# Making the SSM output kernel Y per pair of groups on POOL, inside pass 1, in place of one block of work on DVE

## The chip, the cores and the metric

The kernel runs on the 8 cores of one Trainium2 chip. Each core takes half a prompt sequence (1024 of 2048 tokens, with a look at what precedes them) and 16 of the 128 sample sequences; the cores don't talk to each other. A time is the device time in microseconds of the slowest core. The engines of a core are named as the profile names them: PE (matmul), DVE (vector), ACT (scalar), POOL (GpSimd) and SP (which issues DMAs).

## The reference

One layer of a decoder: a combined projection `u = x @ w_in`, a pooling mixer on one half of the channels, a state-space mixer (S5) on the other half, output projection, three layer norms, cross-attention over 256 memory tokens, and a gated feed-forward with a short convolution. Only the state-space mixer matters here. It has 64 groups of 16 channels, each with 64 complex states:

```python
lam_bar = jnp.exp(lam * dt)
b_bar = ((lam_bar - 1.0) / lam)[:, :, None] * lax.complex(b_re, b_im)
bu = jnp.einsum('gnc,btgc->btgn', b_bar, uf)
bu = bu.at[:, 0].add(lam_bar[None] * h0)
_, h = lax.associative_scan(_ssm_combine, (a, bu), axis=1)      # a is lam_bar at every step
y = jnp.real(jnp.einsum('gcn,btgn->btgc', c, h)) + d_skip * uf
z = gelu(y);  out = z * sigmoid(z @ w_glu + b_glu)
```

## The kernel before

The scan over time is done in blocks of 16 tokens. Within a block the mixer is a matrix product; between blocks runs a recurrence of 128 steps. The program is one stream of operations with named tiles. A small framework (`FW`) gives each operation waits on those whose tiles it reads or overwrites, on its own engine too (only PE's operations don't wait for PE); `retire(old, new)` makes the first use of a new name wait for the last uses of older names in the same memory. Each engine runs its operations in the order of the program. In order:

- `phase1` and `phase2`: the projections and the pooling mixer.
- `phase3_tables`: DVE and ACT make the powers of `lam_bar`, `PWre` and `PWim` (128 partitions x 32 pairs of groups x 33 powers; two groups of 64 states fill the 128 partitions, so 64 groups are 32 pairs), then small tables (`sm_BBre`, `sm_ncim`, ...). POOL makes X (powers times b_bar, twelve operations of 128x2048 with T2 and T3 as scratch; line 565). DVE makes Y (powers times c, real and negated imaginary part: in four parts of eight pairs, for each of the two a product, a product and a difference, 24 operations of 128x2176 with T0 and T1 as scratch; lines 566 to 578). POOL then copies COEF and L16 out of the powers, twelve operations of 128x32.
- `phase3_main`, pass 1: POOL clears two UT tiles and a part of SP. SP lies where T0 to T3 lie, so `fw.retire(["T0", "T1", "T2", "T3"], ["SP"])` makes that clearing wait for the last use of all four. Then comes a loop over 64 groups. `p1_stageA(g)` makes, for even groups, D4 on POOL (128x512, for a pair, two tiles in turn), multiplies X by D4 on PE, and transposes the inputs on PE; ACT and DVE in turn evacuate. `p1_stageB(g)` multiplies the two and, for odd groups, copies the pair's result to SP. Stage A of group g+1 is issued ahead of stage B of group g. Pass 1 does not read Y.
- The scan: 128 steps of three small DVE operations (TW, TT, CUR), each step followed by a copy into SP on POOL. It begins when all of SP is there. Behind it come the state of the sample sequences (`cmul`, with scratch TQ, in memory that lay under small tables) and the conversion of SP to bf16 (SBF) on ACT.
- Pass 2 (`p2_stageA`, `p2_stageB`): reads X, Y and SBF and makes the output; Y is read here for the first time.
- `phase3_glu`, `phase4` (output projection, norm), `phase5` (attention), `phase6` (feed-forward). Every one of them depends on the one before.

Nearly all elementwise operations are recorded by one helper, so L86 (and L190 to L192 for copies) is their line in every row; the names of the tiles tell them apart. YimN is the tile of `Yim`.

Of the kernel before, what the change touches and what calls it, by code (L numbers as in the profile page):

```python
# [6 lines left out]
F32 = mybir.dt.float32  # L7
BF16 = mybir.dt.bfloat16
AF = mybir.ActivationFunctionType
ALU = mybir.AluOpType  # L10
# [8 lines left out]
CH = 16  # L19
# [187 lines left out]
OFF_BT = 70656 + 35328  # L207
# [243 lines left out]
class KernSSM:  # L451
# [10 lines left out]
    def phase3_tables(self):  # L462
        fw = self.fw
# [11 lines left out]
        T = [self.sb("T%d" % i, [128, 2176], F32, OFF_SP + i * 8704) for i in range(4)]  # L475
        BTX = OFF_BT + 17664
        sm = {}
# [9 lines left out]
        PWre = self.PWre = self.misc("PWre", [128, 32, 33], F32)  # L487
        PWim = self.PWim = self.misc("PWim", [128, 32, 33], F32)
# [8 lines left out]
        Yre = self.Yre = self.sb("Yre", [128, 32, 17, CH], BF16, OFF_AT)  # L497
        Yim = self.Yim = self.sb("YimN", [128, 32, 17, CH], BF16, OFF_AT + 17408)
# [5 lines left out]
        e = "dve"  # L504
        S = lambda n: ["sm_" + n]
# [19 lines left out]
        fw.op("act", "activation", r=["T3"], w=["T3"], out=A[3], in_=A[3], func=AF.Sin, scale=TWO_PI_LO)  # L525
        self.tt(e, PWre, A[1], A[3], ALU.mult, ["T1", "T3"], ["PWre"])
        PW = ["PWre", "PWim"]
        p1re, p1im = PWre[:, :, 17], PWim[:, :, 17]
        self.tt(e, sm["den"], sm["lre"], sm["lre"], ALU.mult, S("lre"), S("den"))
        self.tt(e, sm["nre"], sm["lim"], sm["lim"], ALU.mult, S("lim"), S("nre"))  # L530
        self.tt(e, sm["den"], sm["den"], sm["nre"], ALU.add, S("den") + S("nre"), S("den"))
        fw.op(e, "reciprocal", r=S("den"), w=S("den"), out=sm["den"], in_=sm["den"])
        self.ts(e, sm["nre"], p1re, -1.0, ALU.add, PW + S("den"), S("nre"))
        self.tt(e, sm["kre"], sm["nre"], sm["lre"], ALU.mult, S("nre") + S("lre"), S("kre"))
        self.tt(e, sm["dt"], p1im, sm["lim"], ALU.mult, PW + S("lim") + S("a"), S("dt"))
        self.tt(e, sm["kre"], sm["kre"], sm["dt"], ALU.add, S("kre") + S("dt"), S("kre"))
        self.tt(e, sm["kre"], sm["kre"], sm["den"], ALU.mult, S("kre") + S("den"), S("kre"))
        self.tt(e, sm["kim"], p1im, sm["lre"], ALU.mult, PW + S("lre"), S("kim"))
        self.tt(e, sm["dt"], sm["nre"], sm["lim"], ALU.mult, S("nre") + S("lim") + S("kre"), S("dt"))
# [4 lines left out]
        t2 = T[1][:, 0:512].rearrange("p (g c) -> p g c", c=CH)  # L544
        self.tt(e, t1, bc_c(sm["kre"]), sm["bre"], ALU.mult, S("kre") + S("bre") + PW, ["T0"])
        self.tt(e, t2, bc_c(sm["kim"]), sm["bim"], ALU.mult, S("kim") + S("bim") + PW, ["T1"])
        self.tt(e, sm["BBre"], t1, t2, ALU.subtract, ["T0", "T1"], S("BBre"))
# [4 lines left out]
        for h in range(2):  # L552
            gs = slice(16 * h, 16 * h + 16)
            v1 = T[2][:, 0:2048].rearrange("p (g s c) -> p g s c", s=8, c=CH)
            v2 = T[3][:, 0:2048].rearrange("p (g s c) -> p g s c", s=8, c=CH)
# [3 lines left out]
            bbim = sm["BBim"][:, gs, :].unsqueeze(2).to_broadcast([128, 16, 8, CH])  # L559
            rr = PW + S("BBre") + S("BBim")  # L560
            for (o_, x1, y1, x2, y2, op) in ((Xre, npre, bbre, npim, bbim, ALU.subtract),
# [1 line left out]
                self.tt("pool", v1, x1, y1, ALU.mult, rr + ["X"], ["T2"])  # L563
                self.tt("pool", v2, x2, y2, ALU.mult, rr + ["X"], ["T3"])
                self.tt("pool", o_[:, gs], v1, v2, op, ["T2", "T3"], ["X"])
        for h in range(4):
            gs = slice(8 * h, 8 * h + 8)
            v1 = T[0][:, 0:2176].rearrange("p (g s c) -> p g s c", s=17, c=CH)
            v2 = T[1][:, 0:2176].rearrange("p (g s c) -> p g s c", s=17, c=CH)
            ppre = PWre[:, gs, 16:33].unsqueeze(3).to_broadcast([128, 8, 17, CH])  # L570
            ppim = PWim[:, gs, 16:33].unsqueeze(3).to_broadcast([128, 8, 17, CH])
            bc_s = lambda v: v[:, gs, :].unsqueeze(2).to_broadcast([128, 8, 17, CH])
            rr = PW + S("cre") + S("cim") + S("ncim")
            for (o_, x1, y1, x2, y2) in ((Yre, ppre, bc_s(sm["cre"]), ppim, bc_s(sm["cim"])),
                                         (Yim, ppre, bc_s(sm["ncim"]), ppim, bc_s(sm["cre"]))):
                self.tt(e, v1, x1, y1, ALU.mult, rr + ["YT"], ["T0"])
                self.tt(e, v2, x2, y2, ALU.mult, rr + ["YT"], ["T1"])
                self.tt(e, o_[:, gs], v1, v2, ALU.subtract, ["T0", "T1"], ["YT"])
        for t, mi in ((0, 16 + 15), (1, 16 + 7)):
            cv = COEF[:, :, 4 * t:4 * t + 4]  # L580
            self.copy("pool", cv[:, :, 0], PWre[:, :, mi], PW, ["COEF"])
# [7 lines left out]
        self.dbg("PWre", PWre, PW)  # L589
        self.dbg("PWim", PWim, PW)  # L590
        self.dbg("Xre", Xre, ["X"], BF16)
        self.dbg("Yre", Yre, ["YT"], BF16)
        self.dbg("YimN", Yim, ["YT"], BF16)
        self.dbg("BBre", sm["BBre"], S("BBre"))


# [24 lines left out]
class KernSSM2:  # L621
    def phase3_main(self, stop=None):
        fw = self.fw
        UU, UUs = self.UU, self.UUs
        Xre, Xim, Yre, Yim = self.Xre, self.Xim, self.Yre, self.Yim
# [2 lines left out]
        p_ssm = self.dout("p_ssm", [128, 2, 32])  # L628
        s_ssm = self.dout("s_ssm", [128, 2, 32, 16])
        o = OFF_WS  # L630
        SBF = self.sb("SBF", [128, 2, 32, K1], BF16, o); o += 18432
        SPS = self.sb("SPS", [128, 2, 32, 16], F32, o); o += 4096
        sets = []
        for i in range(2):
            d = {}
# [7 lines left out]
        o = OFF_WS + 29824  # L643
# [24 lines left out]
        def p1_stageA(g):  # L668
            g2, par = g // 2, g % 2
            st = sets[g % 2]  # L670
            si = g % 2
            D4 = sets[g2 % 2]["D4"]
            dk = "D4%d" % (g2 % 2)
            if par == 0:
                self.tt("pool", D4, COEF[:, g2, :].unsqueeze(2).to_broadcast([128, 8, 64]),
                        I64R.unsqueeze(1).to_broadcast([128, 8, 64]), ALU.mult, ["COEF", "CST", "WSR"], [dk])
            rows = slice(64 * par, 64 * par + 64)
            pB, kB = self.bank()
            for t in range(2):
                a_ = D4[rows, 4 * t:4 * t + 2, :].rearrange("p a n -> p (a n)")  # L680
                b_ = D4[rows, 4 * t + 2:4 * t + 4, :].rearrange("p a n -> p (a n)")
                fw.op("pe", "matmul", r=["X", dk], w=[kB], out=pB[:, t * 128:(t + 1) * 128],
                      lhsT=Xre[rows, g2, :, :].rearrange("p s c -> p (s c)"), rhs=a_, start=True, stop=False)
                fw.op("pe", "matmul", r=["X", dk], w=[kB], out=pB[:, t * 128:(t + 1) * 128],
                      lhsT=Xim[rows, g2, :, :].rearrange("p s c -> p (s c)"), rhs=b_, start=False, stop=True)
            self.copy(self.evac_eng(), st["BCT"], pB[:, 0:256].rearrange("p (t n) -> p t n", t=2),
                      [kB], ["BCT%d" % si])
            transposes(g, st, si)
# [26 lines left out]
        e = "dve"  # L715
# [6 lines left out]
        for k in range(128):  # L722
# [9 lines left out]
        fw.dma("sp", None, "p_ssm", r=["CUR0"], out=p_ssm, in_=CUR[0][:, 0:2, :])  # L732
        H0 = self.sb("H0", [128, 2, 32, 16], F32, OFF_SP - 0 + 0) if False else None
        h0t = self.sb("H0t", [128, 2, 32, 16], F32, OFF_BT + 17664)
        tq = [self.sb("TQ%d" % i, [128, 32, 16], F32, OFF_BT + 17664 + 4096 + 2048 * i) for i in range(3)]
        allsm = ["sm_" + n for n in ("bre", "bim", "cre", "cim", "BBre", "BBim", "ncim", "lre", "lim", "lstep",
                                     "dt", "a", "th", "den", "nre", "kre", "kim")]
        fw.retire(allsm, ["H0t", "TQ"])
        fw.dma("sp", None, "ld_h0", w=["H0t"], out=h0t, in_=h0_d)
        PWre, PWim = self.PWre, self.PWim  # L740
# [3 lines left out]
        PW = ["PWre", "PWim"]  # L744

        def cmul(out_re, out_im, are, aim, bre_, bim_, rk, wk):
            self.tt(e, tq[0], are, bre_, ALU.mult, rk + ["TQ"], ["TQ"])
            self.tt(e, tq[1], aim, bim_, ALU.mult, rk + ["TQ"], ["TQ"])
            self.tt(e, tq[2], are, bim_, ALU.mult, rk + ["TQ"], ["TQ"])
            self.tt(e, out_re, tq[0], tq[1], ALU.subtract, ["TQ"], wk)  # L750
            self.tt(e, tq[0], aim, bre_, ALU.mult, rk + ["TQ"], ["TQ"])
            self.tt(e, out_im, tq[2], tq[0], ALU.add, ["TQ"], wk)

        cmul(SPS[:, 0], SPS[:, 1], n12re, n12im, h0t[:, 0], h0t[:, 1], PW + ["H0t", "WSR"], ["SPS"])
        cmul(h0t[:, 0], h0t[:, 1], l16re, l16im, SPS[:, 0], SPS[:, 1], PW + ["SPS"], ["H0t"])
        self.tt(e, h0t, h0t, SP[:, :, :, 129:K1 + 1], ALU.add, ["H0t", "SP"], ["H0t"])
        fw.dma("sp", None, "s_ssm", r=["H0t"], out=s_ssm, in_=h0t)
        self.copy("act", SBF[:, :, :, 0:128], SP[:, :, :, 0:128], ["SP", "SPo", "WSR"], ["SBF"])
        self.copy("act", SBF[:, :, :, 128:K1], SPS, ["SPS"], ["SBF"])
        self.dbg("SP", SP, ["SP", "SPo"])  # L760
# [4 lines left out]
        for i in range(2):  # L765
            d = {}
# [7 lines left out]
        for i in range(2):  # L774
            fw.op("pool", "memset", r=["SBF"], w=["UT%d" % i], ap=sets2[i]["UT"], constant=0.0)
            fw.op("pool", "memset", r=["SBF"], w=["CCP%d" % i], ap=sets2[i]["CCP"], constant=0.0)
        Z2 = self.Z2 = self.sb("Z2", [128, 16, G, CH], BF16, OFF_SP)
# [74 lines left out]
class KernRest:  # L852
# [67 lines left out]
    def phase3_glu(self):  # L920
        fw = self.fw
# [38 lines left out]
        self.sg_off = [self.a2_off(1024) for i in range(2)]  # L960
        SG = [self.sb("SG%d" % i, [128, 512], BF16, self.sg_off[i]) for i in range(2)]
        ABT = self.ABT
        fw.retire(["H0t", "TQ"], ["ABT%d" % m for m in range(8, 16)])
        sgi = [0]

        def epi(mo, banks):
# [510 lines left out]
```

How the kernel before makes its waits and increments, by code:

```python
                def body(e, mine=mine, ename=ename):  # L128
                    waited = {}
                    for o in mine:
                        need = {}
                        for d in o.deps:
                            sem, val = ops[d].sig
                            key = id(sem)
                            if waited.get(key, 0) >= val:
                                continue
                            if key not in need or need[key][1] < val:
                                need[key] = (sem, val)
                        for key, (sem, val) in need.items():
                            e.wait_ge(sem, val)
                            waited[key] = val
                        ins = o.fn(e)
                        if o.sig is not None:
                            ins.then_inc(o.sig[0], 16 if o.is_dma else 1)
                    if ename == final_wait_eng:
                        for k in dma_keys:
                            e.wait_ge(dsem[k], dcnt[k])
```

## Time and profile before

| | us |
|---|---|
| median of two timed runs | 3094.3 (3092.46 to 3096.14) |
| the profiled execution, its own time | 3089.33 |
| its span on the slowest core (core 5) | 3087.7 |
| spans of the eight cores | 3069.4 to 3087.7 |
| median span of cores 0 to 3, of cores 4 to 7 | 3077.1, 3080.6 |
| busy: PE, DVE, ACT, POOL | 2111.6, 1201.3, 654.0, 485.4 |

The span is the time from the first to the last instruction on a core; the execution's own time lies around it. Busy time is a sum over the whole program. All starts in the rows are microseconds from the beginning of the span of core 5. "Idle before" is the time an engine stood before an instruction, with what released it.

### The profile page before, as it was taken

What the parts mean: (1) busy time and instruction counts of PE and PEld (TensorE: products, weight loads), DVE (VectorE), ACT (ScalarE), POOL (GpSimd) and SP (SyncE); (2) the same over time, 40 slices, a digit from 0 to 9 for tenths busy, and PEclk for the clock granted to TensorE, in tenths of its full rate; (3) what the DMA queues carried; (4) which work ended last, traced back from release to release, by engine and by line L of the source; (5) the groups of instructions that cost most, each with busy time, mean ns of one, the idle gap of its engine ahead of it and who ended that gap; (6) DMA issues with size and microseconds to landing.
All of it is one profiled execution on the core that took longest, in us unless ns stands there. A gap on an engine that the chain in (4) does not pass through costs nothing.

```text
span 3087.7 us, 42436 instructions; the slowest of 8 cores (3069.4 to 3087.7 us)
## 1 busy us (share of the span) xinstructions
PE 2111.6 (68%) x14584; PEld 1138.2 (37%) x14584; DVE 1201.3 (39%) x2691; ACT 654.0 (21%) x1371; POOL 485.4 (16%) x623
## 2 busy tenths in 40 slices
PE   1994102910597951679654694499999999999980
PEld 1872001600243420444422341244444444444430
DVE  0122288367561244000433226433433434343457
ACT  0110010300352032011422112233213031230122
POOL 0001257323340112000011002200000000000012
PEclk9997655555697985889955697699999999999995
DMA  9206600000008303964079920345444444444322
GB/s 159 37 6 39 33 0 0 1 1 1 15 2 197 58 1 61 183 117 76 15 127 169 157 42 0 55 70 77 63 82 70 69 61 71 77 63 79 56 35 117
DMA packets 178161, 196.49 MB, mean 64 GB/s; under 512 B 130208, under 2 KB 135200, under 8 KB 176928
## 3 DMA queue, kind: packets, MB, share of 16 engines
q0 software_dynamic: 44608, 165.54, 32.3%
q1 hardware_dynamic: 133344, 28.25, 6.0%
q8 instruction: 121, 1.98, 0.3%
q14 instruction: 88, 0.72, 0.1%
HBM read 343.69 MB, written 15.61 MB: 116 GB/s over the span
## 4 chain that ended last, share of the span: by engine, by line
PE 57%; DVE 18%; DMA 15%; issue 5%; another core or an unknown queue 2%; ACT 2%; DVEq 1%; POOL 1%; ACTq 0%; POOLq 0%; SPq 0%
PE psb L86 50%; DVE LNT L86 5%; PE psb L278 4%; DMA ws<-kTs 3%; DMA Es<-poolT 3%; DVE T L86 3%; DMA p_mem_kT<-STG 2%; PE psbf L86 2%; DVE CUR L86 2%; DMA p_mem_v<-STG 1%; DVE TW L86 1%; DMA ws<-w_out 1%; DVE TT L86 1%; DVE SM L86 1%
## 5 line engine op out<-in xcount | busy, mean ns | idle before, releaser
L86 PE MATMUL psb<-AT,ws 128*128 128x512 bf16 (+1 forms) x5760 | 905.8, 321 | 97.9 <-DMA ws<-w_gate 83.9
L86 PEld LDWEIGHTS psb<-AT,ws 128*128 128x128 bf16 x5760 | 445.0, 98 | 557.8 <-issue 107.4
L86 PE MATMUL psb<-ACTG,ws 128*128 128x512 bf16 (+1 forms) x2112 | 334.7, 320 | 15.7 <-DVE RT L86 9.1
L86 PEld LDWEIGHTS psb<-ACTG,ws 128*128 128x128 bf16 x2112 | 163.5, 98 | 186.1 <-issue 23.5
L86 DVE TENSOR_TENSOR RT<-RT,psb 128x512 f32<-128x512 f32 (+1 forms) x240 | 128.6, 538 | 132.7 <-PE psb L86 112.6
L86 DVE SCALAR_TENSOR_TENSOR RT<-RT,psb 128x512 f32<-128x512 f32 x144 | 77.4, 538 | 234.3 <-PE psb L86 222.5
L86 PE MATMUL psbf<-CST,UU 128*128 128x128 bf16 x256 | 44.4, 267 | 176.8 <-DVE P2UT L192 173.6
L86 DVE SCALAR_TENSOR_TENSOR CA<-GE,CW,CA 128x975 f32<-128x975 f32 (+3 forms) x176 | 133.8, 760 | 79.2 <-ACT CA L86 65.3
L278 PE MATMUL psb<-ws,XA 128*128 128x256 bf16 x1024 | 114.0, 275 | 63.9 <-DMA ws<-w_in_s 63.9
L192 DVE CAST UE<-psb 128x512 bf16<-128x512 f32 x88 | 41.1, 467 | 238.6 <-ACT PCV L190 232.9
L278 PEld LDWEIGHTS psb<-ws,XA 128*128 128x128 bf16 x1024 | 100.6, 99 | 76.8 <-issue 64.5
L86 PE MATMUL psb<-ABT,ws 128*128 128x512 bf16 (+1 forms) x768 | 122.3, 323 | 8.9 <-DMA ws<-w_out 8.9
L86 PE MATMUL psb<-D,Xre 64*128 64x128 bf16 x128 | 31.8, 298 | 131.6 <-POOL D L86 131.6
L86 ACT ACTIVATE BTt<-RT 128x1104 bf16<-128x1104 f32 x48 | 50.7, 1115 | 329.4 <-PE psb L86 222.7
L190 ACT ACTIVATE GE<-psb 128x512 f32<-128x512 f32 x88 | 55.7, 633 | 277.0 <-PE psb L86 272.0
L86 DVE TENSOR_REDUCE SM<-psb 4x1 f32<-4x256 f32 (+2 forms) x100 | 40.9, 409 | 185.6 <-PE psb L86 185.3
L86 PE MATMUL psb<-MT,ws 128*128 128x256 bf16 x256 | 35.5, 307 | 107.9 <-DMA ws<-w_k 107.9
L86 PE MATMUL psb<-ws,BTt 128*4 128x256 bf16 x256 | 64.3, 404 | 59.2 <-DMA ws<-kTs 59.2
L86 POOL TENSOR_SCALAR AT<-LNT,GB 128x1104 bf16<-128x1104 f32 x48 | 60.5, 1261 | 204.8 <-DVE LNT L86 204.8
L86 PEld LDWEIGHTS psbf<-CST,UU 128*128 128x128 bf16 x256 | 16.4, 105 | 206.2 <-issue 206.2
L239 POOL DMA_DIRECT2D ws<-w_down x48 | 25.7, 536 | 413.1 <-PE psb L86 413.1
L86 ACT ACTIVATE RT<-LNT,GB 128x1104 f32<-128x1104 f32 x48 | 62.9, 1311 | 122.1 <-DVE LNT L86 122.1
(216 smaller groups left out, 2779.5 us busy)
## 6 DMA issues: line engine op xcount, KB each, us to landing
ws<-w_gate POOLq DMA_DIRECT2D x22, 1024.0 KB, 8.4
ws<-w_up POOLq DMA_DIRECT2D x22, 1024.0 KB, 8.6
ws<-w_down POOLq DMA_DIRECT2D x40, 512.0 KB, 6.3
ws<-kTs POOLq DMA_DIRECT2D x16, 1024.0 KB, 16.1
ws<-vs POOLq DMA_DIRECT2D x16, 1024.0 KB, 14.1
RT<-xr SPq DMA_DIRECT2D x4, 2208.0 KB, 32.7
yT<-RT SPq DMA_DIRECT2D x4, 2208.0 KB, 7.3
XA<-xa POOLq DMA_DIRECT2D x4, 2048.0 KB, 34.8
```

The lines of the kernel that those rows point to most:

```text
L86: fn = lambda e, name=name, kw=kw: getattr(e, name)(**kw)
L190: self.fw.op("act", lambda e: e.activation(out=out, in_=in_, func=AF.Copy), r=r, w=w)
L192: self.fw.op(eng, lambda e: e.tensor_copy(out=out, in_=in_), r=r, w=w)
L239: self.fw.dma("pool", lambda e: e.dma_start(out=dst, in_=src, max_dma_last_dim=8192), key, w=[key])
L278: fw.op("pe", lambda e, ps=ps, kc=kc, s=s, W=W: e.matmul(ps[:, 0:256], XA[:, kc, s, :], W[:, kc, :], start=(kc == 0), stop=(kc == KC - 1)) ...
```

## The change

Y is no longer made by DVE in `phase3_tables`. In `p1_stageA`, for even groups, behind D4, POOL makes Y for that pair: for each of the two parts two products and a difference of 128x272, with two new scratch tiles YV of its own that lie at the beginning of SBF's memory. The tables that Y reads (`cre`, `cim`, `ncim`) thus live on through pass 1, so the scratch of `cmul` moves and shrinks from three tiles to two, and its products come in another order. The names that are retired change with it.

```diff
@@ phase3_tables
         PW = ["PWre", "PWim"]
+        self.sm = sm
@@
-        for h in range(4):
-            gs = slice(8 * h, 8 * h + 8)
-            v1 = T[0][:, 0:2176].rearrange("p (g s c) -> p g s c", s=17, c=CH)
-            v2 = T[1][:, 0:2176].rearrange("p (g s c) -> p g s c", s=17, c=CH)
-            ppre = PWre[:, gs, 16:33].unsqueeze(3).to_broadcast([128, 8, 17, CH])
-            ppim = PWim[:, gs, 16:33].unsqueeze(3).to_broadcast([128, 8, 17, CH])
-            bc_s = lambda v: v[:, gs, :].unsqueeze(2).to_broadcast([128, 8, 17, CH])
-            rr = PW + S("cre") + S("cim") + S("ncim")
-            for (o_, x1, y1, x2, y2) in ((Yre, ppre, bc_s(sm["cre"]), ppim, bc_s(sm["cim"])),
-                                         (Yim, ppre, bc_s(sm["ncim"]), ppim, bc_s(sm["cre"]))):
-                self.tt(e, v1, x1, y1, ALU.mult, rr + ["YT"], ["T0"])
-                self.tt(e, v2, x2, y2, ALU.mult, rr + ["YT"], ["T1"])
-                self.tt(e, o_[:, gs], v1, v2, ALU.subtract, ["T0", "T1"], ["YT"])
@@ phase3_main
         o = OFF_WS
+        YV = [self.sb("YV%d" % i, [128, 17, CH], F32, o + 1088 * i) for i in range(2)]
         SBF = self.sb("SBF", [128, 2, 32, K1], BF16, o); o += 18432
@@ p1_stageA
             if par == 0:
                 self.tt("pool", D4, COEF[:, g2, :].unsqueeze(2).to_broadcast([128, 8, 64]),
                         I64R.unsqueeze(1).to_broadcast([128, 8, 64]), ALU.mult, ["COEF", "CST", "WSR"], [dk])
+                ppre = self.PWre[:, g2, 16:33].unsqueeze(2).to_broadcast([128, 17, CH])
+                ppim = self.PWim[:, g2, 16:33].unsqueeze(2).to_broadcast([128, 17, CH])
+                bc_j = lambda v: v[:, g2, :].unsqueeze(1).to_broadcast([128, 17, CH])
+                smk = lambda n: ["sm_" + n]
+                rr = ["PWre", "PWim"] + smk("cre") + smk("cim") + smk("ncim")
+                for (o_, y1, y2) in ((Yre, self.sm["cre"], self.sm["cim"]), (Yim, self.sm["ncim"], self.sm["cre"])):
+                    self.tt("pool", YV[0], ppre, bc_j(y1), ALU.mult, rr + ["WSR"], ["YV0"])
+                    self.tt("pool", YV[1], ppim, bc_j(y2), ALU.mult, rr + ["WSR"], ["YV1"])
+                    self.tt("pool", o_[:, g2, :, :], YV[0], YV[1], ALU.subtract, ["YV0", "YV1"], ["YT"])
@@ phase3_main, behind the scan
-        tq = [self.sb("TQ%d" % i, [128, 32, 16], F32, OFF_BT + 17664 + 4096 + 2048 * i) for i in range(3)]
-        allsm = ["sm_" + n for n in ("bre", "bim", "cre", "cim", "BBre", "BBim", "ncim", "lre", "lim", "lstep",
-                                     "dt", "a", "th", "den", "nre", "kre", "kim")]
+        tq = [self.sb("TQ%d" % i, [128, 32, 16], F32, OFF_BT + 17664 + 8192 + 2048 * i) for i in range(2)]
+        allsm = ["sm_" + n for n in ("bre", "bim", "BBre", "BBim")]
@@ cmul
-            self.tt(e, tq[2], are, bim_, ALU.mult, rk + ["TQ"], ["TQ"])
             self.tt(e, out_re, tq[0], tq[1], ALU.subtract, ["TQ"], wk)
-            self.tt(e, tq[0], aim, bre_, ALU.mult, rk + ["TQ"], ["TQ"])
-            self.tt(e, out_im, tq[2], tq[0], ALU.add, ["TQ"], wk)
+            self.tt(e, tq[0], are, bim_, ALU.mult, rk + ["TQ"], ["TQ"])
+            self.tt(e, tq[1], aim, bre_, ALU.mult, rk + ["TQ"], ["TQ"])
+            self.tt(e, out_im, tq[0], tq[1], ALU.add, ["TQ"], wk)
@@ behind cmul, and in phase3_glu
+        fw.retire(["YV0", "YV1"], ["SBF"])
-        fw.retire(["H0t", "TQ"], ["ABT%d" % m for m in range(8, 16)])
+        fw.retire(["H0t", "TQ"] + ["sm_" + n for n in self.sm], ["ABT%d" % m for m in range(8, 16)])
```

## Rows read from the trace of the kernel before

**Rows 1.** The page: the chain that ended last, shares of the span by engine.
```profile
PE 57%; DVE 18%; DMA 15%; issue 5%; another core or an unknown queue 2%; ACT 2%; DVEq 1%; POOL 1%; ACTq 0%; POOLq 0%; SPq 0%
```

**Rows 2.** Busy time by windows, core 5; start:end and length in us, then the engines.
```profile
core 5: us, PE busy (x) PEld busy (x) DVE busy (x) ACT busy (x) POOL busy (x), PEclk, DMA share, GB/s
418.10:521.10 103.00, 0.00 (x0) 0.00 (x0) 101.22 (x24) 0.00 (x0) 98.43 (x27) 0.50 0.00 0
521.10:628.20 107.10, 105.29 (x709) 65.50 (x709) 36.06 (x114) 36.78 (x112) 33.32 (x33) 0.50 0.00 1
628.20:787.00 158.80, 0.70 (x4) 0.20 (x3) 115.35 (x385) 0.30 (x1) 53.31 (x128) 0.50 0.00 1
...
828.00:918.00 90.00, 87.15 (x682) 44.12 (x680) 61.66 (x209) 51.17 (x158) 41.17 (x104) 1.00 0.01 2
```

**Rows 3.** The chain that ended last, in order of time: start us, us, what.
```profile
418.12 8.26 DVE T L86 x2
...
521.14 1.05 POOL D L86
```

**Rows 4.** Timeline of DVE, 417 to 437 us: start us, us, engine, line, operation.
```profile
418.12 2.42 DVE L86 TENSOR_TENSOR T<-PWre,sm_cre 128x2176 f32<-128x2176 f32 x1
420.46 5.91 DVE L86 TENSOR_TENSOR T<-PWim,sm_cim 128x2176 f32<-128x2176 f32 x1
426.47 5.72 DVE L86 TENSOR_TENSOR Yre<-T,T 128x2176 bf16<-128x2176 f32 x1
```

**Rows 5.** Timeline of POOL, 417 to 522 us.
```profile
418.25 5.83 POOL L86 TENSOR_TENSOR T<-PWre,sm_BBre 128x2048 f32<-128x2048 f32 x1 [51.55 <-DVE sm_ncim L86]
424.05 5.86 POOL L86 TENSOR_TENSOR T<-PWim,sm_BBim 128x2048 f32<-128x2048 f32 x1
430.05 6.49 POOL L86 TENSOR_TENSOR Xre<-T,T 128x2048 bf16<-128x2048 f32 x1
...
518.40 0.61 POOL L86 MEMSET UT<- 128x288 bf16 x2
521.02 0.20 POOL L86 MEMSET SP<- 128x64 f32 x1 [2.00 <-DVE YimN L86]
```

**Rows 6.** Groups of POOL by shape: count, busy us, mean ns of one, idle before.
```profile
L192 POOL COPY SP<-CUR 128x64 f32<-128x64 f32 x128 | 53.3, 416 | 113.1 <-DVE CUR L86 112.0 <-DVE TW L86 1.1
L86 POOL TENSOR_TENSOR D<-COEF,CST 128x512 bf16<-128x512 f32 x32 | 33.3, 1041 | 65.7 <-PE psb L86 65.7
...
L192 POOL COPY COEF<-PWre 128x32 f32<-128x32 f32 x4 | 9.1, 2278 | 0.4
L348 POOL TENSOR_TENSOR E<-E 128x924 f32<-128x924 f32 x3 | 6.4, 2127 | 0.0
L354 POOL TENSOR_TENSOR Es<-Es 128x288 f32<-128x288 f32 x4 | 2.7, 665 | 33.4 <-DMA Es<-poolT 33.4
L354 POOL TENSOR_TENSOR Es<-Es 128x272 f32<-128x272 f32 x3 | 1.9, 637 | 0.0
L351 POOL TENSOR_TENSOR E<-E 128x65 f32<-128x65 f32 x4 | 1.2, 302 | 0.6
```

**Rows 7.** Who waited for whom, 521 to 628 us: total us, times, longest.
```profile
PE psb L86 <- POOL D L86: 131.6, 1, 131.6
```

**Rows 8.** Timeline of POOL and DVE: the ends of pass 1 and the scan's first product.
```profile
521.14 2.04 POOL L86 TENSOR_TENSOR D<-COEF,CST 128x512 bf16<-128x512 f32 x2
527.24 0.46 DVE L192 COPY SP<-psb 128x288 f32<-128x288 f32 x1 [0.40 <-PE psb L86]
527.75 1.04 POOL L86 TENSOR_TENSOR D<-COEF,CST 128x512 bf16<-128x512 f32 x1 [2.48 <-PE psb L86]
...
619.09 1.04 POOL L86 TENSOR_TENSOR D<-COEF,CST 128x512 bf16<-128x512 f32 x1 [2.22 <-PE psb L86]
627.53 0.46 DVE L192 COPY SP<-psb 128x288 f32<-128x288 f32 x1 [1.25 <-PE psb L86]
...
628.23 0.29 DVE L86 TENSOR_TENSOR TW<-L,CUR 128x128 f32<-128x128 f32 x1
```

More of the change, by code:

```diff
@@ L591, in phase3_tables @@
         self.dbg("Xre", Xre, ["X"], BF16)
-        self.dbg("Yre", Yre, ["YT"], BF16)
-        self.dbg("YimN", Yim, ["YT"], BF16)
         self.dbg("BBre", sm["BBre"], S("BBre"))
```

## Prediction

> **What bounds the kernel now.** The page comes first: the matmul engine carries 57% of the chain that ended last, DVE 18%, POOL 1% [rows 1]. So POOL has room on the whole, but an average over 3087.7 us says nothing of the stretch that the edit touches. I cut that stretch out with the table of windows [rows 2]. From 418.1 to 521.1 us DVE is busy for 101.22 of 103 us and POOL for 98.43, while PE issues nothing: this is the stage that builds the tables X (POOL) and Y (DVE). From 521.1 to 628.2 PE is busy 105.29 of 107.1 us at a granted clock of 0.50, its 1.2 GHz level: pass 1, where POOL has only 33.32 us of work. Then DVE's serial scan runs to 787 us and PE stands still.
>
> The chain of waits, in order of time, shows which of the two busy engines of the first stretch counts: it follows DVE's Y operations from 418.12 on and steps onto POOL's first D4 at 521.14 [rows 3]. The link is the clearing of SP on POOL, which has to wait for T0 and T1 and stood idle 2.00 us for the last Y operation [rows 5]. But POOL came out of its own work only then: its two clearings of UT began at 518.40 [rows 5]. Both engines end together, so taking DVE's part away gains nothing unless POOL becomes faster too. Whether it does is the first question.
>
> In pass 1 the reader is to see who waits for whom: PE waited for a D4 once, the 131.6 us before the stage began, while POOL's D4s waited 65.7 us for PE in all [rows 6, 7]. PE sets the pace. From the fourth D4 (527.75) to the 32nd (619.09) 28 intervals take 91.34 us, 3.26 us per pair of groups [rows 8].
>
> **What the change removes.** 24 DVE operations of 128x2176 go. They share something with POOL's X operations, as the timelines of the two engines show [rows 4, 5]. The first Y operation runs from 418.12 to 420.54 (2.42 us). POOL's first product starts at 418.25 and ends at 424.08. DVE's second starts at 420.46 and ends at 426.37, which is 2.29 us behind POOL's end. POOL's second ends at 429.91, 3.54 us behind DVE's. Each holds the other off for its whole length. The Trainium skill, SBUF — State Buffer, section "SBUF: two separate sides", states this as an exclusive lock on a shared port pair, taken by a VectorE instruction with two SBUF inputs; by this rule, the trace agrees.
>
> So POOL alone pays 424.08 − 420.54 = 3.54 us for a product, and for a difference with bf16 output 436.54 − 432.19 = 4.35 (it starts at 430.05 with 6.49 us, and the DVE operation before it ends at 432.19) [rows 4, 5]. Between dependent operations lie 0.14 us (429.91 to 430.05). One set of two products and a difference: 3.54 + 3.54 + 0.14 + 4.35 + 0.14 = 11.7 us, four sets 46.8.
>
> Behind them come twelve copies and scalings of 128x32. They take 2.28 us (the COEF copies) in the trace, about one DVE operation each [rows 6]. Free of DVE I take 0.30 us, the 65-element sum on POOL, between nothing and the 0.42 us of a 64-element copy [rows 6]: 3.6 us, between 0 and 5. Gaps and three clearings add 1.0. The first D4 then starts at 418.25 + 46.8 + 3.6 + 1.0 = 469.7 instead of 521.14: **51.4 us earlier**. PE, ACT and DVE had nothing else to do there; all tables that pass 1 reads (X, COEF) are POOL's.
>
> **What it adds.** Per pair of groups six POOL operations of 128x272, 192 in all, between one D4 and the next. The nearest row is the pooling sum of the same size, 272 elements in rows of 17, 0.637 us; with the 288-element row (0.665) it gives 1.75 ns per element and a fixed 0.16 us [rows 6]. Scaling X's own products and differences, which have the same broadcast operands, with that fixed part: product 0.16 + 3.38 × 272/2048 = 0.61 us, difference 0.16 + 4.19 × 272/2048 = 0.72 us. A set: 0.58 (two products in a row overlap by 0.03, 424.05 against 424.08) + 0.61 + 0.14 + 0.72 + 0.14 = 2.19 us. Two sets and one D4 (1.04, two in 2.04) [rows 6, 8] make 5.4; D4 doesn't depend on the last difference, so its gap goes: **5.3 us per pair against PE's 3.26**. From below, without the fixed part (0.47 and 0.58): 4.5. From above, at the rate of the 924-element sums, 2.13 us or 2.3 ns per element [rows 6]: a product 0.63 without a fixed part and 0.79 with it, the difference longer by 4.35/3.54 as above: 5.5 to 6.5.
>
> So POOL becomes the pace of pass 1. Everything behind a Y operation in POOL's queue is the next D4; PE's queue is in order, so the stage-A matmuls of the next pair wait for it, and with them the stage-B matmuls behind, the evacuations, and the scan. PE's clock doesn't enter, since PE no longer sets the pace.
>
> From the last D4 to the scan: pair 0 took 6.56 us from D4's start (521.14) to the end of its SP copy (527.70) [rows 8], and the scan's first product comes 0.24 us behind the last such copy: 6.8 us. The last Y operations on POOL (4.3 us behind that D4) fit beside it, so the scan's copies on POOL aren't late.
>
> Scan starts: 469.7 + 31 × 5.3 + 6.8 = **640.8 us, against 628.23 [rows 8]: 12.6 us later.** Of the 51.4 us gained, 64 are given back.
>
> **The rest at nothing.** DVE's evacuations in pass 1 read PSUM, and D4 stood at 1.04 us in all 32 cases beside 36.06 us of DVE work in 114 operations, 0.32 us each [rows 2, 6]: I count no collision; if each Y operation met one evacuation, the pair would cost up to 1.9 us more, a rival below. The two temporaries in place of three behind the scan change the order of the same count of products, each waiting for the one before it under one key as now. The scratch of Y (YV) lies where SBF comes; SBF is written over 150 us later. The fewer names retired for H0t and the more for ABT concern work long done. ld_h0 stays behind p_ssm in SP's queue as before. No DMA is added or moved.
>
> Everything behind the scan depends on it, so the shift reaches the end one to one. The profiled execution took 3089.3 us, so the sum is 3102; the two timed runs lie 3 to 7 us above it, and on their median 3094.3 it is 3107. I say **3106 us**.
>
> **Rivals.** (1) *The Y operations are cheaper than the rows say.* The break-even is (628.23 − 6.8 − 469.7)/31 = 4.89 us per pair. At the lower bound of 4.5, scan at 616: −12 us, 3082. The utter limit is PE's 3.26: −51 us, 3043, 1.7%. For it: broadcast operands are read cheaply in X. Against: six operations would have to fit in 2.2 us, 0.37 each, where 272 elements cost 0.637. Chance 0.16, nearly all of it between 3082 and 3094.
>
> (2) *POOL's two-input rate is that of the 924-element sums everywhere, or the evacuations collide.* A 2048-element operation then costs 4.7 us (2.3 ns each), a set 14.4, the first D4 starts near 481, and a pair costs 5.5 to 6.5: 481 + 31 × 6.0 + 6.8 = 674, +46 us, 3140. For it: those sums, too, have two f32 inputs and lie in this kernel [rows 6]. Against: the 3.54 us worked out above. Chance 0.14. The Trainium skill, GPSIMD Engine Reference, section "Performance versus the Vector engine", speaks against the change in the same sense: it measures 4497 ns for a 2048-element sum on GPSIMD and 2293 on VectorE and keeps elementwise work on VectorE. An estimate from that page puts the first D4 at 478 and a pair at 6.0, +41 us; the trace agrees on DVE's 2.42 us and differs on POOL's product.
>
> (3) *Slower by over 2%: POOL's X operations are slow by themselves*, 5.8 us and not 3.54. The first D4 then comes only about 2 us earlier, at 519, and 272 elements cost 5.8 × 272/2048 = 0.77 (the difference, from 6.49, 0.86): a pair 6.2, scan at 519 + 192 + 7 = 718, +90 us, 3184. It decides from a pair of 6.9 us with the early start, or 5.3 with the late one. Against: copies of 32 elements that last as long as a DVE operation. Chance 0.04.
>
> **How the numbers follow.** The forecast (pair between 4.9 and 5.8 us, 3094 to 3122) has 0.66. Eight in ten reach from part of rival 1 to most of rival 2: 3086 to 3140. About 2% (62 us) is what a measurement of this kernel can tell from no change. Faster by that much is beyond even PE's limit: 0.01. Slower: rival 3 and the tail of rival 2, 0.05. Within: 0.94.
>
> **What the changed profile would show.** X products of about 3.5 us and differences of 4.35 back to back; the first D4 near 470; D4s 5.3 us apart with POOL busy throughout and PE now waiting for POOL at each pair; the scan's first product near 641, and the same 159 us of scan. I am wrong if D4s are under 4.9 us apart, if X products stay near 5.8 us, or if a 272-element operation stretches when a DVE evacuation lies beside it. The clock, at 1.00 from 828 us on here, some way into pass 2 [rows 2], may rise some us sooner or later and blur the sum.

## The result and the profile after

The changed kernel is 0.67% slower: ratio 1.0067 to the kernel before, 95% interval [1.0036, 1.0099], with a median of 3123.06 us against 3116.03 us of the kernel before on the same chip. (Some executions of every kernel show a lower clock on one die and are longer for that; the ratios leave them out, the medians don't.) On the median of the two runs shown before, 3094.3 us, the ratio makes 3115 us, +21 us [+11, +31]; I had said 3106, +12. It is a small loss, a third of the 2% (62 us) that the prediction had named as the least a measurement could tell from no change; the interval turned out narrower than that.

The profiled execution took 3120.75 us; its slowest core is core 7 with a span of 3119.2 us. All starts of after below are its microseconds. The page shows where the work went: DVE from 1201.3 to 1097.7 us, POOL from 485.4 to 563.3, and in the chain that ended last POOL has 6% where it had 1% [rows 1].

```profile
PE 2139.9 (69%) x14584; PEld 1146.5 (37%) x14584; DVE 1097.7 (35%) x2667; ACT 651.7 (21%) x1371; POOL 563.3 (18%) x815
PE 51%; DMA 16%; DVE 15%; POOL 6%; issue 6%; ACT 3%; another core or an unknown queue 2%; DVEq 1%; POOLq 0%; ACTq 0%; SPq 0%
```

The windows of the two stretches that the edit touches (start:end and length in us, then the engines' busy time), to be held against [rows 2]:

```profile
core 7: us, PE busy (x) PEld busy (x) DVE busy (x) ACT busy (x) POOL busy (x), PEclk, DMA share, GB/s
418.20:471.70 53.50, 0.00 (x0) 0.00 (x0) 0.00 (x0) 0.00 (x0) 50.93 (x27) 0.50 0.00 0
471.70:645.60 173.90, 106.44 (x708) 65.48 (x708) 36.00 (x115) 36.65 (x112) 159.35 (x225) 0.50 0.00 1
```

The tables take 53.5 us instead of 103, with POOL alone at work. Pass 1 does the same PE work (106.44 us, before 105.29) in 174 us instead of 107, and POOL, 33 us before, is busy for 159. POOL's timeline shows both halves (start us, us, what; answers to [rows 5, 8]):

```profile
418.25 3.68 POOL L86 TENSOR_TENSOR T<-PWre,sm_BBre 128x2048 f32<-128x2048 f32 x1 [50.86 <-DVE sm_ncim L86]
421.90 3.68 POOL L86 TENSOR_TENSOR T<-PWim,sm_BBim 128x2048 f32<-128x2048 f32 x1
425.72 4.49 POOL L86 TENSOR_TENSOR Xre<-T,T 128x2048 bf16<-128x2048 f32 x1
430.36 3.69 POOL L86 TENSOR_TENSOR T<-PWre,sm_BBim 128x2048 f32<-128x2048 f32 x1
...
466.46 0.24 POOL L192 COPY COEF<-PWre 128x32 f32<-128x32 f32 x1
...
471.73 1.04 POOL L86 TENSOR_TENSOR D<-COEF,CST 128x512 bf16<-128x512 f32 x1
472.73 0.65 POOL L86 TENSOR_TENSOR YV<-PWre,sm_cre 128x272 f32<-128x272 f32 x1
473.34 0.65 POOL L86 TENSOR_TENSOR YV<-PWim,sm_cim 128x272 f32<-128x272 f32 x1
474.13 0.76 POOL L86 TENSOR_TENSOR Yre<-YV,YV 128x272 bf16<-128x272 f32 x1
475.03 0.65 POOL L86 TENSOR_TENSOR YV<-PWre,sm_ncim 128x272 f32<-128x272 f32 x1
...
477.14 1.04 POOL L86 TENSOR_TENSOR D<-COEF,CST 128x512 bf16<-128x512 f32 x1
```

Without DVE beside it, an X product falls from 5.8 to 3.68 us and a 32-element copy from 2.28 to 0.24 [rows 5, 6]. Then, between one D4 and the next, stand the six Y operations: 477.14 − 471.73 = 5.41 us. The table of waits (total us, times, longest) reverses [rows 7]: PE waited for a D4 once before, and now it does at every pair.

```profile
PE psb L86 <- POOL D L86: 147.5, 32, 82.2
```

The scan's first product comes at 645.59 us; before, on core 5, it came at 628.23 [rows 8]:

```profile
645.59 0.29 DVE L86 TENSOR_TENSOR TW<-L,CUR 128x128 f32<-128x128 f32 x1
```

The two stretches can be read on every core from its timeline: A is the time from the start of the first X product to that of the first D4, B from there to the scan's first copy into SP. On all eight cores A is 102.9 before and 53.5 after, B 108.1 to 108.5 before and 175.1 after. So −49.4 + 66.9 = **+17.5 us**, 0.56% of 3116, and the measured interval holds it. The whole span of the slowest core grew by 31.5 us; where the rest is from stands in the last section.

### The profile page after: what moved, and what is told of

Read it like the earlier page. It is cut to its first block, busy times and chain, and to the rows that moved or that the text cites. A ratio compares the mean times of both kernels' runs of the same rounds, so it can differ in the third digit from the quotient of the medians.

```text
span 3119.2 us, 42686 instructions; the slowest of 8 cores (3067.5 to 3119.2 us)
## 1 busy us (share of the span) xinstructions
PE 2139.9 (69%) x14584; PEld 1146.5 (37%) x14584; DVE 1097.7 (35%) x2667; ACT 651.7 (21%) x1371; POOL 563.3 (18%) x815
## 4 chain that ended last, share of the span: by engine, by line
PE 51%; DMA 16%; DVE 15%; POOL 6%; issue 6%; ACT 3%; another core or an unknown queue 2%; DVEq 1%; POOLq 0%; ACTq 0%; SPq 0%
PE psb L86 45%; DVE LNT L86 5%; PE psb L278 4%; DMA ws<-kTs 3%; DMA Es<-poolT 3%; POOL YV L86 2%; DMA GS<-convT 2%; DMA p_mem_kT<-STG 2%; DVE CUR L86 2%; DMA p_mem_v<-STG 1%; PE psbf L86 1%; DVE TW L86 1%; DMA ws<-w_k 1%; DVE TT L86 1%
## 5 line engine op out<-in xcount | busy, mean ns | idle before, releaser
L86 DVE TENSOR_TENSOR RT<-RT,psb 128x512 f32<-128x512 f32 (+1 forms) x240 | 128.4, 538 | 129.5 <-PE psb L86 109.9
L239 POOL DMA_DIRECT2D ws<-w_up x22 | 15.7, 715 | 442.8 <-PE psb L86 405.8
## 6 DMA issues: line engine op xcount, KB each, us to landing
RT<-xr SPq DMA_DIRECT2D x4, 2208.0 KB, 31.5
XA<-xa POOLq DMA_DIRECT2D x4, 2048.0 KB, 35.8
```

Source lines behind the costliest of these rows:

```text
L86: fn = lambda e, name=name, kw=kw: getattr(e, name)(**kw)
L239: self.fw.dma("pool", lambda e: e.dma_start(out=dst, in_=src, max_dma_last_dim=8192), key, w=[key])
```

## Experiments

The theory under test: a DVE operation with two inputs from SBUF and a POOL operation that reads SBUF exclude each other, so that taking Y off DVE frees POOL (A falls by 49); and the Y operations then set POOL's pace in pass 1 (B grows by 67), one to one in the end. Rivals: A falls for another reason (X waited for data, the small copies); pass 1 got slower for another reason than the Y operations' own time (collisions with evacuations, clock); the shift is absorbed behind the scan. Every kernel is described by A and B (means over its eight cores), the sum against before's 102.9 + 108.2 as a ratio to 3116 us, and the measured ratio:

| kernel | A | B | 1 + shift/3116 | measured [95%] |
|---|---|---|---|---|
| before | 102.9 | 108.2 | 1 | 1 |
| after | 53.5 | 175.1 | 1.0056 | 1.0067 [1.0036, 1.0099] |
| e1, no Y | 53.5 | 108.2 | 0.984 | 0.9879 [0.9817, 0.9941] |
| e3, Y twice on POOL | 53.5 | 320.6 | 1.0523 | 1.0507 [1.0443, 1.0571] |
| e8, Y for two pairs at once | 53.5 | 157.0 | 0.9998 | 1.0032 [0.9981, 1.0082] |
| e2, after's Y on DVE | 54.1 | 160.7 | 1.0012 | 1.0018 [0.9990, 1.0046] |
| e4, before with X on DVE | 87.4 | 108.2 | 0.9950 | 0.9954 [0.9926, 0.9982] |
| e7, before, evacuations on ACT | 102.9 | 107.9 | 0.9999 | 1.0016 [0.9976, 1.0055] |
| e5, large Y on DVE in pass 1 | 100.8 | 109.6 | 0.9998 | 1.0010 [0.9985, 1.0036] |
| e9, e5 with Y held back until X is done | 71.6 | 109.6 | 0.9904 | 0.9888 [0.9849, 0.9927] |
| e10, e2 with Y held back, evacuations on ACT | 53.8 | 111.8 | 0.9854 | 0.9877 [0.9824, 0.9929] |
| e6, e11, e12, X and large Y on DVE | 28.1 | 109.9 | 0.9765 | 0.9762 [0.9725, 0.9800] (e12) |

No kernel's sum lies outside its interval, so whatever moves the scan's start moves the end by as much, as far as intervals of 8 to 20 us either way can tell.

**e1, nothing in Y's place.**

```diff
 p1_stageA: the Y block (two sets of three tt on "pool") is gone
+        for y_ in (Yre, Yim):
+            fw.op("dve", "memset", w=["YT"], ap=y_, constant=0.0)
```

> The changed kernel without its 192 Y operations: Y is left out (its two tiles are cleared once on DVE), so this time is the gain of the removal alone. Theory (Y on POOL between the D4s is what costs, the freed port is what gains): first D4 near 472 us as with the change, 3.26 us from D4 to D4 as before the change, the scan's first product near 472 + 31 x 3.26 + 6.8 = 580 us, 48 us ahead of the kernel before and 66 ahead of the change; ratio to the kernel before about 0.985. Rival (pass 1 got slower for another reason, its matmuls or evacuations): the pair stays above 4 us and the scan starts behind 600.

A stays at 53.5, B falls back to 108.2 and D4s are 3.26 us apart. Both terms of the change stand alone here: −49 us from taking DVE's two-input operations away from X, and the whole growth of B from the Y operations. DVE is not idle beside X here: its two clearings of Y take 7.31 us each there, and X's products stay at 3.68.

**e3, every Y operation twice.**

```diff
-                for (o_, y1, y2) in ((Yre, ...), (Yim, ...)):
+                for (o_, y1, y2) in ((Yre, ...), (Yim, ...)) * 2:
```

> The change with every Y operation issued twice (the result is the same). Theory: POOL's queue is the pace, so a pair costs 1.0 + 2 x 4.4 = 9.8 us, the scan starts at 472 + 31 x 9.8 + 6.8 = 783 us, 137 us later than with the change, and all of it reaches the end: ratio to the kernel before about 1.05. Rival (PE or the evacuations have part of the pace, or a later stage takes the delay up): less than 100 us more at the end.

B grows by another 145.5 us, where I had 137 from 4.4 us per pair. From start to start the six operations of a pair take 2 × (0.61 + 0.79 + 0.90) = 4.6 us, times 31 pairs 143; the other 2.7 us lie behind the last pair, where the scan's first copy into SP has to wait on POOL for that pair's second set. The measured ratio has all of it at the end, within its interval. That the first six cost only 66.9 us in B is because PE's own 3.26 us per pair hide the rest: 5.41 − 3.26 = 2.15 us, times 31 pairs = 66.7.

**e8, one set for two pairs, 128x544.**

```diff
-                ppre = self.PWre[:, g2, 16:33]...            # and so on, for pair g2
+                if g2 % 2 == 0:
+                    q2 = slice(g2, g2 + 2)
+                    ppre = self.PWre[:, q2, 16:33]...        # the same six operations, on two pairs
```

> The change with Y for two pairs in one POOL operation (128x544, 96 operations in place of 192). From 2048 and 272 elements as the change showed them (3.68 and 0.647, 4.49 and 0.758 us) the fixed part is 0.18 us and 544 elements cost 1.11 and 1.33: a set 3.8, two pairs 2 x 3.8 + 2 x 1.0 - 0.1 = 9.5 us, 4.74 per pair in place of 5.41: 154 us from the first D4 to the scan in place of 174, ratio about 1.000. If the gaps and fixed parts were no real cost of the queue (rival), 5.4 stays and the ratio stays near 1.007.

Twice the elements take 1.11 us for a product where 272 take 0.647, so 0.18 us of each operation is fixed (2 × 0.647 − 1.11), where I had 0.16 (group of POOL, busy, mean ns, then idle):

```profile
L86 POOL TENSOR_TENSOR YV<-PWre,sm_cre 128x544 f32<-128x544 f32 x16 | 17.8, 1112 | 0.0
```

B falls by 18 us. The loss is gone, as far as the interval tells, but no gain appears.

**e4, the other way round: X beside Y on DVE, in the kernel before.**

```diff
-                self.tt("pool", v1, x1, y1, ALU.mult, rr + ["X"], ["T2"])      # and the two below it
+                self.tt("dve", v1, x1, y1, ALU.mult, rr + ["X"], ["T2"])
```

> The kernel before with X's twelve operations on DVE instead of POOL, so both tables are made by one engine. Theory (the two engines exclude each other for whole operations, and DVE needs 2.3 to 2.4 us where POOL needs 3.7 to 4.5): 12 x 2.3 + 24 x 2.43 = 87 us in place of 103, first D4 near 506 us instead of 521, scan near 613, ratio 0.995. Rival (the engines share the time without excluding each other): one engine has to do both, 120 us or more, first D4 behind 530.

All 36 operations one after another on DVE are done 15.5 us sooner than shared out between two engines. This is the exclusion at its plainest: sharing gains nothing, since only one works at a time, and POOL takes 3.68 us for what DVE does in 2.29. The Trainium skill, Perfetto Trace Analysis, section "Optimizing Scalar/DVE Operations", says that offloading between GPSIMD and DVE might not help, since they share a port into SBUF; these runs agree, 102.9 us shared against 87.4 on one.

**e2, after's Y operations on DVE.**

```diff
-                    self.tt("pool", YV[0], ppre, bc_j(y1), ALU.mult, rr + ["WSR"], ["YV0"])   # and the two below it
+                    self.tt("dve", YV[0], ppre, bc_j(y1), ALU.mult, rr + ["WSR"], ["YV0"])
```

> The change with the same 192 operations of 128x272 at the same places, but on DVE. Theory: POOL's queue is free, a product costs DVE about 272/0.9 ns + 0.16 = 0.43 us, six cost 2.6 and the evacuations 1.1 on the same engine; they lie ahead of the evacuations that PE waits for, and D4 and Y hold each other off. Pair between 3.7 and 4.7 us, scan between 594 and 624 us, ratio 0.988 to 0.999. Rival (what costs is the work itself inside pass 1, whichever engine): 5.4 us per pair and no gain against the change.

I had expected 3.7 to 4.7 us per pair and a gain; it was 4.95 (from the fourth D4 to the 32nd) and no gain against the kernel before. A DVE operation took 0.44 us, as expected. What I had not asked is what stands behind it in DVE's queue. The timeline of core 5 in pass 1:

```profile
519.55 1.04 POOL L86 TENSOR_TENSOR D<-COEF,CST 128x512 bf16<-128x512 f32 x1 [3.24 <-PE psb L86]
519.68 1.21 DVE L86 TENSOR_TENSOR YimN<-YV,YV 128x272 bf16<-128x272 f32 x1
520.92 0.29 DVE L192 COPY UT<-psbf 128x256 bf16<-128x256 bf16 x1
521.12 0.45 DVE L192 COPY SP<-psb 128x288 f32<-128x288 f32 x1
521.30 0.18 ACT L190 ACTIVATE UT<-psbf 64x16 bf16<-64x16 bf16 x1 [3.11 <-DVE UT L192]
521.50 0.38 ACT L190 ACTIVATE BCT<-psb 128x256 bf16<-128x256 f32 x1
521.62 0.37 PE L86 MATMUL psbf<-CST,UU 128*128 128x128 bf16 x2 [2.29 <-ACT UT L190]
```

The copy of UT out of PSUM waits behind six Y operations; ACT waits for it (3.11 us), PE for ACT (2.29). The last Y operation is stretched from 0.44 to 1.21 us besides, by the D4 beside it. Two suspects, the order of the queue and the exclusion; e10 takes away the first alone.

**e7, e10: the evacuations off DVE.** e7 is the control, the kernel before with pass 1's evacuations on ACT; e10 is e2 with that, and with Y also waiting for X.

```diff
-        return "act" if self.ev_i % 2 else "dve"
+        return "act" if self.ev_i % 2 or getattr(self, "ev_act", False) else "dve"
...
-                rr = ["PWre", "PWim"] + smk("cre") + smk("cim") + smk("ncim")       # e10 only
+                rr = ["PWre", "PWim"] + smk("cre") + smk("cim") + smk("ncim") + ["X"]
```

> The kernel before, with all evacuations of pass 1 on ACT (before: ACT and DVE in turn). Alone it should do nothing: per pair ACT then has 2 x (0.39 + 0.39 + 0.18) + 0.41 = 2.3 us of work under PE's 3.26. From the first D4 to the scan 107 us as before, ratio 1.00. If ACT's latency enters (rival), more than 115 us. It is the control for the two kernels that follow.

> As the kernel with Y's 192 small operations on DVE, with the evacuations of pass 1 on ACT and Y behind X. That kernel had 160.6 us from the first D4 to the scan. If it was slow because evacuations stood behind Y in DVE's queue (theory), it now falls to 108 to 122 us: DVE needs 192 x 0.44 us and gaps, some 95, plus D4's 33. If D4 and Y exclude each other at PE's cost (rival), it stays above 140 us. Ratio 0.985 to 0.99 by the theory, 0.995 or more by the rival.

e7 leaves B at 107.9: ACT carries all of pass 1's evacuations without a loss. In e10, with the same 192 DVE operations at the same places of the program, B is 111.8 and not 160.7. D4 and Y still hold each other off there (Y operations, 0.44 us alone, have means of 0.52 to 0.60), but PE's pairs are back at 3.26 us. With no evacuation between them DVE runs the Y operations one behind the other, from 475.94 us on, and what sets the scan's start is now their end, not PE's (core 7):

```profile
587.82 0.41 ACT L190 ACTIVATE SP<-psb 128x288 f32<-128x288 f32 x1 [1.19 <-PE psb L86]
590.83 0.44 DVE L86 TENSOR_TENSOR YimN<-YV,YV 128x272 bf16<-128x272 f32 x1
591.59 0.29 DVE L86 TENSOR_TENSOR TW<-L,CUR 128x128 f32<-128x128 f32 x1
```

The last copy into SP is done at 588.23; the scan's first product stands behind the last Y operation in DVE's queue and starts 3.4 us later. So the queue's order was what made e2 slow, and e10 keeps 46 of the 49 us that the change gains and gives back.

**e5, e9, e6: large Y operations on DVE, in pass 1.** 24 operations of 128x2176 as in the kernel before, one behind stage A of each of the first 24 pairs, evacuations on ACT, scratch YV in SBF's memory.

```diff
+                yops.append((YV[0], ppre, bc_s(n1), ALU.mult, rr, ["YV0"]))      # ... 24 of them
...
             transposes(g, st, si)
+            if par == 0 and g2 < len(yops):
+                self.tt("dve", *yops[g2])
```

> Y in pass 1 as in the change, but as the old 24 DVE operations of 128x2176, one behind each of the first 24 pairs, with the evacuations of pass 1 on ACT. Theory: nothing that PE waits for lies behind Y in a queue, and a D4 is held off by one DVE operation at most; 2.43 + 1.04 = 3.47 us per pair for 24 pairs and 3.26 for the rest: about 112 us from the first D4 to the scan, 46 us earlier than before in all, ratio 0.985. Rival (the exclusion between D4 and Y decides wherever Y lies): 4.5 us per pair or more, 140 us, ratio above 0.994.

This missed. In program order Y stood in pass 1; in time it did not (core 6):

```profile
426.81 2.43 DVE L86 TENSOR_TENSOR YV<-PWre,sm_cre 128x2176 f32<-128x2176 f32 x1
426.95 5.83 POOL L86 TENSOR_TENSOR T<-PWre,sm_BBre 128x2048 f32<-128x2048 f32 x1 [52.60 <-DVE sm_ncim L86]
429.15 5.91 DVE L86 TENSOR_TENSOR YV<-PWim,sm_cim 128x2176 f32<-128x2176 f32 x1
```

With no evacuation left in DVE's queue there was nothing for it to wait for, so it ran Y ahead, beside X, and A is 100.8, close to the 102.9 of before: the same 5.83 and 5.91 us as in [rows 4, 5]. e9 adds one wait, Y's operations also read the name of X:

```diff
-            rr = ["PWre", "PWim", "sm_cre", "sm_cim", "sm_ncim", "WSR"]
+            rr = ["PWre", "PWim", "sm_cre", "sm_cim", "sm_ncim", "WSR", "X"]
```

> As the kernel with Y spread over pass 1 on DVE, but Y's first operation also waits for the last X on POOL. The spread kernel gained nothing because DVE, with no evacuations left to wait for, ran its Y operations ahead of their place and met X again (101 us from the first X to the first D4, as before the change). Theory: with the wait, X runs alone (54 us from the first X to the first D4), and pass 1 stays at 110 us: 48 us earlier at the scan than before, ratio 0.985. Rival (Y and D4 exclude each other at the cost of pass 1): pass 1 over 125 us, ratio above 0.99.

X is free of DVE now, yet A is 71.6 and not 53.5. Y started at once behind X and met the next thing that POOL does, the small copies (timeline of core 1):

```profile
473.72 0.24 POOL L192 COPY COEF<-PWre 128x32 f32<-128x32 f32 x1
474.09 0.24 POOL L192 COPY COEF<-PWim 128x32 f32<-128x32 f32 x1
474.15 2.45 DVE L86 TENSOR_TENSOR YV<-PWre,sm_cre 128x2176 f32<-128x2176 f32 x1 [48.88 <-POOL COEF L192]
...
476.95 4.66 POOL L192 COPY COEF<-PWre 128x32 f32<-128x32 f32 x2
```

0.24 us each until DVE starts, then 2.33, about a whole DVE operation. The 32-element copy pays 2.1 us more, as the 2048-element product did (5.83 − 3.68 = 2.15): the price did not depend on how small the operation was. In pass 1 D4 is held off in the same way (groups of POOL in that stretch, same core):

```profile
L86 POOL TENSOR_TENSOR D<-COEF,CST 128x512 bf16<-128x512 f32 x32 | 64.5, 2029 | 36.2 <-PE psb L86 35.8 <-PE psbf L86 0.3
```

Its mean is 2.03 us instead of 1.04, but POOL still idles 35.8 us for PE, and B is 109.6: there the hold-off is hidden, since a D4 has the 3.26 us of PE's pair.

e6 is e5 with X on DVE too, e11 and e12 are the same kernel again, for its interval.

> As the kernel with Y spread over pass 1 on DVE, and X too on DVE. X then costs 12 x 2.3 to 2.4 us = 28 to 29 in place of 48: first D4 about 20 us earlier, ratio 0.979, so just faster by 2% than the kernel before. Rival (the small copies of COEF on POOL, held off by DVE, eat the gain): ratio 0.985 or more.

> The kernel with X and Y on DVE and the evacuations of pass 1 on ACT, once more for an interval. From its first trace: 28.1 us from the first X to the first D4 in place of 102.9, 109.9 us of pass 1 in place of 108.2, so 73 us less than the kernel before: ratio 0.976.

> The kernel with X and Y on DVE and the evacuations of pass 1 on ACT, for an interval: 73 us less than the kernel before by its two traces, ratio 0.976; if the gain is given back behind the scan (rival), 0.985 or more.

e6 (3033.65 and 3033.23 us) and e11 (3032.73 and 3047.28) had two comparable runs each, too few for an interval; e12 gave 0.9762 [0.9725, 0.9800], medians 3038.94 us against 3117.03. It beats the kernel before by 2.4% and, by the two ratios (0.9762 to 1.0067; the two were not timed side by side), the changed one by 3.0%. Its stretch A, in e6 (core 3):

```profile
415.61 0.24 POOL L192 COPY COEF<-PWre 128x32 f32<-128x32 f32 x1 [44.87 <-DVE sm_den L86]
...
420.98 0.61 POOL L86 MEMSET UT<- 128x288 bf16 x2
...
423.39 2.28 DVE L86 TENSOR_TENSOR T<-PWre,sm_BBre 128x2048 f32<-128x2048 f32 x1
...
451.38 0.21 POOL L86 MEMSET SP<- 128x64 f32 x1 [29.79 <-DVE Xim L86]
451.50 6.17 POOL L86 TENSOR_TENSOR D<-COEF,CST 128x512 bf16<-128x512 f32 x2
453.51 3.26 DVE L86 TENSOR_TENSOR YV<-PWim,sm_cim 128x2176 f32<-128x2176 f32 x1
```

Twelve X operations of 2.29 us fill the 28 us, POOL's small copies and clearings are done before X begins, and the first D4 starts at 451.50. Y then lies beside pass 1, where neither DVE nor POOL has much to do.

## Why the prediction was right

**The exclusion held, by its size.** I took X's operations free of DVE as 3.54 and 4.35 us, from the distance between the end of a DVE operation and the end of POOL's next; they took 3.68 and 4.49, 0.14 more each. (It may be that a POOL operation that stands ready behind one of DVE has its start behind it already; no run tests that.) From X's start to the first copy at 466.46 it is 48.2 us, against 46.8. A copy took 0.24 us, not 0.30, but with the gaps between them and the clearings the stretch to the first D4 took 5.3, not 4.6. So D4 came at 471.73, where I had 469.7: a gain of 49.4 us, not 51.4. Rival 3 (X slow by itself) fell with the first row of POOL's timeline. Rival 2's 2.3 ns per element for every operation fell too: a product took 1.8 ns per element (3.68 us), though a difference came close, at 2.2 (4.49 us). The Trainium skill, GPSIMD Engine Reference, section "Performance versus the Vector engine", has the 4497 ns for a sum of 2048 elements that I had cited; the trace agrees for a difference of two full operands (4.49 us) and differs for a product with a broadcast one (3.68).

**The pair on POOL held, a little short.** Product 0.647 us (I had 0.61), difference 0.76 (0.72), pair 5.41 (5.3). From start to start five of the six Y operations took 0.03 to 0.04 more than I had reckoned, the last of them 0.01 less, and D4 0.04 less. Times 31 the 0.11 is 3.4 us. Groups of POOL between 414 and 660 us (busy, mean ns, then idle):

```profile
L86 POOL TENSOR_TENSOR D<-COEF,CST 128x512 bf16<-128x512 f32 x32 | 33.3, 1041 | 0.0
L86 POOL TENSOR_TENSOR Yre<-YV,YV 128x272 bf16<-128x272 f32 x32 | 24.3, 760 | 4.6
...
L86 POOL TENSOR_TENSOR YV<-PWre,sm_ncim 128x272 f32<-128x272 f32 x32 | 20.7, 647 | 4.6
```

POOL never waited for anything in pass 1 but its own results. Rival 1 needed under 4.89 us per pair, and fell. The other half of rival 2, evacuations that collide with Y, fell too: each group of 32 products has a mean of 647 ns beside 115 DVE operations in pass 1, and D4 1041 ns as before.

**The tail and the shift held.** From the last D4's start at 471.73 + 31 × 5.41 = 639.4 to the scan's first product at 645.59 are 6.2 us, where I had 6.8. The last Y operation ended at 644.83, just under the last copy into SP (645.35), so that it fitted beside it, but with half a microsecond to spare:

```profile
639.38 1.04 POOL L86 TENSOR_TENSOR D<-COEF,CST 128x512 bf16<-128x512 f32 x1
644.07 0.76 POOL L86 TENSOR_TENSOR YimN<-YV,YV 128x272 bf16<-128x272 f32 x1
644.89 0.46 DVE L192 COPY SP<-psb 128x288 f32<-128x288 f32 x1 [1.25 <-PE psb L86]
```

Sum: scan at 645.6, not 640.8, of which 2.0 is the first D4 and 3.4 the pair, −0.6 the tail. Against 628.23 that is +17.4 for my +12.6. Both big terms, 51 gained and 64 given back, were within 5% of what came; the shift is their small difference and so came out some 40% larger. e3 and e1 show, within their intervals, that the shift reaches the end one to one. What I had put at nothing behind the scan's start was nothing: from its first product to the first output of pass 2 the eight cores took 177.0 to 178.0 us before and 176.7 to 177.9 after. The shift's share in the measured +0.67% is 0.56; the other 0.11 is inside the interval.

**What I did not see.** The prediction priced the move to POOL rightly and looked no further than the diff. That both halves of the stage were better on one engine could have been read from [rows 4, 5] already: 24 operations of 2.42 us and 12 of 2.28 (2.42 × 2048/2176) are 85 us, less than the 103 of the two engines together.

## What to carry to other kernels

Two engines that exclude each other are one engine with two speeds. Work shared between DVE operations with two SBUF inputs and POOL operations that read SBUF cost about the sum of both here: X alone took 48 us on POOL, Y's 24 operations of 2.43 us are 58 on DVE, and together they took 103. Taking one part away gives its time back only as long as the work doesn't return on the slower engine, in the loop that sets the pace. Where work is moved, ask three things: what stands behind it in the new queue (e2), what holds it where you put it (e5: an operation with nothing to wait for runs ahead to where it hurts), and whom it meets there (e9). And price a small operation by what it may meet, not by its size.

## What the runs showed that I had not expected

**The moment when the clock rises in pass 2 differs from core to core.** All kernels begin pass 2 at the granted clock 0.50, the 1.2 GHz level, with PE busy throughout. Windows of core 0 in the changed kernel:

```profile
830.00:850.00 20.00, 20.00 (x97) 8.29 (x97) 8.51 (x31) 7.24 (x22) 5.65 (x15) 0.50 0.01 2
...
870.00:890.00 20.00, 20.00 (x99) 8.31 (x98) 8.25 (x30) 7.01 (x23) 5.60 (x15) 0.50 0.01 2
890.00:910.00 20.00, 19.74 (x122) 8.88 (x121) 10.33 (x37) 9.05 (x28) 7.06 (x18) 0.72 0.00 1
910.00:940.00 30.00, 29.02 (x228) 14.63 (x227) 20.66 (x70) 17.30 (x54) 14.15 (x36) 1.00 0.01 2
```

and of core 0 in the kernel before:

```profile
803.00:815.00 12.00, 11.90 (x73) 5.50 (x73) 6.17 (x22) 6.36 (x18) 3.97 (x11) 0.70 0.02 9
815.00:830.00 15.00, 14.58 (x117) 7.34 (x113) 10.14 (x36) 8.61 (x27) 7.04 (x18) 1.00 0.01 2
```

The one stays at 0.50 for 75 us of pass 2, with PE busy for 20.00 of 20 us, the other rises to 1.00, the 2.4 GHz level, 5 us into it. From the first to the last output Z of pass 2 it takes 134.7 and 109.0 us; over all kernels and cores of the profiles it goes from 107.7, with the rise at 1 us, to 139.8 at 88 (e8), some 0.37 us for each that the rise is late. In one execution the cores differ by up to 73 us in it in after and 82 in e7, with the same work: in after, cores 0, 2, 5 and 7 were late by 58 to 75 us and the other four by 1 to 10. What sets the moment, the runs don't show.

It explains the profile's +31.5 us. Core 7 of after against core 5 of before: scan's start +17.4, the scan to pass 2 +0.9, pass 2 134.7 − 115.8 = +18.9, all behind it −5.7. The scan's start belongs to the change. Pass 2 doesn't, since the same lateness lies in kernels without Y on POOL: 36 us on one core of before, up to 69 in e1, 58 in e4, 83 in e7. Whether the change makes it more frequent can't be told from one profile of each kernel; the interval over all runs, 11 to 31 us, holds the 17.5 of A and B and leaves room for 13 more at most. A single profile of this kernel, read by its span alone, would have put nearly twice the loss on the change; A and B, the same on all eight cores to 0.5 us, do not.

**POOL's clearings, which read nothing, are not held off.** The two clearings of UT take 0.61 us beside DVE's two-input operations (e6, 420.98, and [rows 5]), as they do with DVE idle (after, 471.07), while a copy of 32 elements, with a single input, pays 2.33 (e9). The Trainium skill, SBUF — State Buffer, section "SBUF: two separate sides", counts a VectorE operation with two SBUF inputs as exclusive only against a GpSimd operation that reads SBUF; the trace agrees.
